# Decoder step on one core: indexer of blocks 1 to 3 moved into the feed-forward tiles of the block before, its search split by tile, waits into linear attention and down projection shortened

## The chip, the cores and the metric

One core of a Trainium2 chip runs the whole program. The metric is the device time of one execution in microseconds (us). Each core has a matrix engine (PE in the profile), a vector engine (DVE), an activation engine (ACT), a general engine (POOL) and a queue that issues DMA transfers (SP). They run side by side and wait for each other by semaphores; within one engine, instructions run in the order in which they are written.

## What is computed

One layer of a decoder, for a prompt of 2048 tokens and 64 sample tokens. Each token is normalised and projected once; the projection is split among an attention group with an indexer, and a gated linear attention group. The indexer decides which 256 earlier keys each query keeps.

```python
def one_block(args):                       # 128 queries
    dots = einsum('bqhd,bsd->bqhs', iqs, idx_keys)          # 8 indexer heads
    score = einsum('bqh,bqhs->bqs', iws, relu(dots))
    score = where(key_pos <= tp, score, -inf)
    _, sel = lax.top_k(score, topk)                          # topk = 256
    ...                                                      # softmax attention over sel, 8 heads
def residual_block(x, attn_o, gla_o, w_out_l, ffn_g, wg, wu, wd):
    x = x + concatenate([attn_o, gla_o]) @ w_out_l
    h = rmsnorm(x, ffn_g)
    u = silu(h @ wg) * (h @ wu)
    return x + u @ wd
```

## The kernel before

The 2048 prompt tokens are four blocks of 512 (0 to 3), each of four tiles of 128 queries (tiles 0 to 15); block 4 is the 64 sample tokens. `SCHED` lists the phases, and each engine walks through that list with code of its own for each phase. The kinds are P (projection, 25 weight tiles), G (gated linear attention), I (indexer), A (attention), F (output projection, norm and feed-forward). Before, the list runs

```python
for b in range(1, NBLK + 1):
    SCHED += [("P", b), ("G", b), ("I", b), ("F", b - 1), ("A", b)]
```

so that the feed-forward of block b-1 stands between the indexer and the attention of block b. The text below calls the time from the last PE matmul of G(b) to the first attention head of A(b) stretch b (b = 1, 2, 3).

**Weights.** Every 128-column weight tile comes as float32 by a DMA of SP, and is split into two float16 halves in one of four places of `ring`: ACT writes the high half (`highs`), DVE or POOL the low half (`lows`). PE multiplies with three matmuls per 128 rows (`three`). Eight tiles of the output projection (O), 44 of gate and up (U) and 32 of down (D) make one F phase. `first_tiles` splits the first four tiles of the next P or F phase during the phase before.

**Indexer.** `IU` numbers the units: one unit is one query tile, one chunk of up to 512 keys and one head. For each, PE makes two matmuls into a PSUM bank, ACT applies relu in place, DVE adds the weighted result to the scores of that tile. There are 64, 96 and 128 units in blocks 1, 2 and 3. In the I phase they pass through eight banks.

**Search.** DVE finds for every query the value of the 256th largest score by building it bit by bit, `STEPS` = 32 steps. A step (`search_step`) counts for each tile how many scores reach the candidate (one instruction over the whole row of scores), then updates the candidates of all tiles with two small instructions, `miss` and `cand`. `end_search` follows: a last count, and six instructions on every chunk of up to 512 keys that write a mask. Before, `start_search` and all 32 steps for the four tiles of block b run on DVE in F(b-1), some of them ahead of the norm (`early_steps`). In block 0, tiles 2 and 3 (`LATE_TILES`) are searched between the heads of A(0) instead (`late_picks`).

**Norm between O and U.** After each O tile ACT copies the result out, POOL adds it to `X`, ACT squares it, PE sums the squares; then ACT and DVE form the root, ACT applies the gain, DVE scales, ACT writes the high half of `H`, POOL the low half, and PE starts U when all eight pieces are there (`f_h`).

**Attention.** A(b) takes 32 heads in turn (four tiles of eight). PE makes logits in three banks, DVE adds the mask and takes the maximum, ACT exponentiates, PE turns and multiplies with the values, DVE scales. DVE masks the first head after all that it has in F(b-1), since its instructions run in order.

## Time and profile before

| | us |
|---|---|
| median of three runs (lowest, highest) | 3982.67 (3956.91, 3987.89) |
| the profiled execution | 3957.66 |
| its span, first to last instruction | 3955.8 |

The profile is of one execution, close to the lowest of the three runs. All busy times and moments below are inside its span. The mean granted PE clock of the execution is 0.905 of full speed.

### The profile page before, as it was taken

What the parts mean: (1) busy time and instruction counts of PE and PEld (TensorE: products, weight loads), DVE (VectorE), ACT (ScalarE), POOL (GpSimd) and SP (SyncE); (2) the same over time, 40 slices, a digit from 0 to 9 for tenths busy, and PEclk for the clock granted to TensorE, in tenths of its full rate; (3) what the DMA queues carried; (4) which work ended last, traced back from release to release, by engine and by line L of the source; (5) the groups of instructions that cost most, each with busy time, mean ns of one, the idle gap of its engine ahead of it and who ended that gap; (6) DMA issues with size and microseconds to landing.
All of it is one profiled execution on the core that took longest, in us unless ns stands there. A gap on an engine that the chain in (4) does not pass through costs nothing.

```text
span 3955.8 us, 57198 instructions
## 1 busy us (share of the span) xinstructions
PE 3279.1 (83%) x19950; PEld 1835.4 (46%) x19950; DVE 2144.8 (54%) x3923; ACT 1794.8 (45%) x2668; POOL 1719.9 (43%) x1292
## 2 busy tenths in 40 slices
PE   4972597799989978899989968799879866999865
PEld 1452345244447452344476532344367742444355
DVE  3625763799115638999244658899944421100155
ACT  0332233555445336554464346554355514554355
POOL 2014202578655024676542033676621014776434
PEclk9995699899999999899999999899989867999866
DMA  2211031223321311232210301232210253232366
GB/s 85 88 32 40 4 101 40 64 90 101 88 77 44 99 37 59 75 101 83 77 65 22 94 27 54 70 106 86 79 35 1 84 164 101 90 105 84 101 195 219
DMA packets 112067, 313.08 MB, mean 79 GB/s; under 512 B 14034, under 2 KB 20514, under 8 KB 111746
## 3 DMA queue, kind: packets, MB, share of 16 engines
q1 hardware_dynamic: 111874, 310.63, 25.2%
q8 instruction: 106, 1.74, 0.2%
q14 instruction: 87, 0.71, 0.1%
HBM read 296.35 MB, written 14.24 MB: 79 GB/s over the span
## 4 chain that ended last, share of the span: by engine, by line
PE 59%; DVE 17%; issue 7%; ACT 5%; DMA 4%; POOLq 3%; POOL 2%; DVEq 2%; SPq 1%; ACTq 0%
PE bank L585 15%; PE bank L587 15%; PE bank L586 15%; DVE spare L1340 7%; PE bank L835 5%; PE bank L824 3%; DVE scores L1573 2%; DVE ring L1308 1%; DMA kT<-in_w_gu 1%; ACT ring L998 1%; DVE R L1627 1%; ACT bank L1138 1%; POOL H L1902 1%; PE bank L810 1%; DVE miss L1343 1%
## 5 line engine op out<-in xcount | busy, mean ns | idle before, releaser
L585 PE MATMUL bank<-H,ring 128*128 128x512 f16 (+2 forms) x2560 | 855.6, 351 | 129.4 <-POOL H L1902 78.1
L586 PE MATMUL bank<-H,ring 128*128 128x512 f16 (+2 forms) x2560 | 855.9, 351 | 0.0
L587 PE MATMUL bank<-H,ring 128*128 128x512 f16 (+2 forms) x2560 | 855.3, 351 | 0.0
L1340 DVE TENSOR_SCALAR_CACHE_REDUCE spare<-scores,cand 128x640 uint8<-128x640 f32 (+4 forms) x448 | 662.5, 1479 | 43.5 <-issue 3.6
L1750 POOL TENSOR_TENSOR ring<-raw,ring 128x1024 f16<-128x1024 f32 (+1 forms) x252 | 487.9, 1941 | 289.9 <-ACT raw L1000 284.5
L998 ACT ACTIVATE ring<-raw 128x1024 f16<-128x1024 f32 (+2 forms) x356 | 348.9, 980 | 390.3 <-PE bank L587 143.9
L585 PEld LDWEIGHTS bank<-H,ring 128*128 128x128 f16 (+1 forms) x2560 | 259.8, 102 | 393.7 <-issue 128.6
L587 PEld LDWEIGHTS bank<-H,ring 128*128 128x128 f16 (+1 forms) x2560 | 261.0, 103 | 246.9 <-issue 8.7
L586 PEld LDWEIGHTS bank<-H,ring 128*128 128x128 f16 (+1 forms) x2560 | 260.2, 102 | 243.3 <-issue 7.4
L1627 DVE CUSTOM_DVE_ANT_0 R<-bank,scores 128x512 f32<-128x512 f32 (+3 forms) x256 | 140.8, 592 | 382.7 <-PE bank L812 373.0
L585 PE MATMUL bank<-R,ring 128*128 128x512 f16 (+1 forms) x880 | 299.0, 355 | 36.7 <-POOL R L1923 25.9
L1260 ACT ACTIVATE mixA<-bank 128x512 f32<-128x512 f32 (+1 forms) x220 | 114.5, 520 | 463.2 <-PE bank L587 463.0
L835 PE MATMUL bank<-vtok,R 128*128 128x128 f32 x2176 | 282.5, 286 | 23.7 <-DVE R L1640 22.2
L586 PE MATMUL bank<-R,ring 128*128 128x512 f16 (+1 forms) x880 | 298.9, 355 | 0.0
L587 PE MATMUL bank<-R,ring 128*128 128x512 f16 (+1 forms) x880 | 298.5, 355 | 0.0
L835 PEld LDWEIGHTS bank<-vtok,R 128*128 128x128 f32 x2176 | 270.6, 202 | 27.1 <-issue 21.4
L1308 DVE SCALAR_TENSOR_TENSOR ring<-raw,ring 128x1024 f16<-128x1024 f32 x104 | 135.3, 1305 | 253.2 <-ACT ring L998 252.2
L1174 ACT ACTIVATE R<-bank 128x512 f32<-128x512 f32 (+3 forms) x320 | 156.8, 530 | 194.3 <-PE bank L824 193.8
L1000 ACT ACTIVATE raw<-raw 128x1024 f32<-128x1024 f32 (+1 forms) x252 | 237.6, 943 | 0.0
L998 ACT ACTIVATE ring<-kT 128x1024 f16<-128x1024 f32 (+2 forms) x189 | 181.1, 963 | 115.9 <-PE bank L587 66.2
L810 PE MATMUL bank<-kT,q 128*128 128x256 f16 (+3 forms) x384 | 128.2, 339 | 123.8 <-DVE mx L1627 94.7
L824 PE MATMUL bank<-cst,R 128*128 128x128 f32 x1088 | 165.6, 290 | 66.9 <-ACT R L1163 63.7
(296 smaller groups left out, 5966.0 us busy)
## 6 DMA issues: line engine op xcount, KB each, us to landing
raw<-in_w_gu SPq DMA_DIRECT2D x132, 512.0 KB, 3.6
raw<-in_w_in SPq DMA_DIRECT2D x104, 512.0 KB, 3.6
kT<-in_w_gu SPq DMA_DIRECT2D x88, 512.0 KB, 3.8
raw<-in_w_d SPq DMA_DIRECT2D x48, 384.0 KB, 3.2
X<-in_xT SPq DMA_DIRECT2D x8, 2048.0 KB, 9.0
raw<-in_w_d SPq DMA_DIRECT2D x48, 320.0 KB, 3.3
raw<-in_w_out SPq DMA_DIRECT2D x24, 512.0 KB, 3.5
kT<-in_w_d SPq DMA_DIRECT2D x32, 384.0 KB, 3.3
```

Of the source, the lines that this page charges most:

```text
L585: mm(o, lhs[0], rhs[0], start=first, stop=False)
L586: mm(o, lhs[0], rhs[1], start=False, stop=False)
L587: return mm(o, lhs[1], rhs[0], start=False, stop=last)
L810: mm(bank[n % 3][:, 0:kn], q[:, h, cq:cq + 128], kT[:, h // 4, 0, k0:k0 + kn], start=True, stop=False)
L824: last = nc.tensor.transpose(bank[3 + n % 2][:, 128 * (t % 4):128 * (t % 4) + 128], lg[:, u % 2, 128 * t:128 * t + 128], ident)
L835: last = mm(bank[5 + u % 2][:, 0:128], pT[:, u % 2, t, :], vtok[:, t, :], start=(t == 0), stop=(t == i))
L998: last = A(ring[:, n % 4, 0, 0:cols], whole[:, 0:cols], ACT.Copy, scale=W_UP)
L1000: last = A(whole[:, 0:cols], whole[:, 0:cols], ACT.Copy, scale=W_UP)
L1308: v.scalar_tensor_tensor(ring[:, n % 4, 1, 0:cols], raw_at(n)[0][:, 0:cols], W_UP, ring[:, n % 4, 0, 0:cols], ALU.mult, ALU.subtract).then ...
L1340: v.tensor_scalar(flags[:, 0:128 * (i + 1)], row_of(i), cut_at[:, i % 4:i % 4 + 1], None, ALU.is_ge, ALU.add, accum_out=tally[:, i % 4:i % ...
L1627: v.tensor_tensor_reduce(lg[:, u % 2, k0:k0 + kn], bank[n % 3][:, 0:kn], m, 1.0 / Q_SCALE, OUTSIDE, ALU.add, ALU.max, mx[:, u % 2, c:c + 1 ...
L1750: g.tensor_tensor(ring[:, n % 4, 1, 0:cols], raw_at(n)[0][:, 0:cols], ring[:, n % 4, 0, 0:cols], ALU.subtract).then_inc(S("w_split"), 1)
```

## The change

The indexer units of blocks 1 to 3 no longer have a phase of their own (`SCHED` keeps I for blocks 0 and 4). F(0), F(1) and F(2) become "woven": each of their weight tiles, O and U, is a slot, and from the second slot on PE puts four units into each slot, one after every second group of 128 rows (`dots_for`), through banks 0 to 3; O now uses banks 4 to 6. ACT makes their relus in the same slots (`relus_for`), DVE their adds (`adds_for`). F starts on PE as soon as its part of G has ended; ACT, DVE and POOL no longer wait there for the ends of all engines.

DVE now searches by groups: two pairs of tiles in blocks 1 and 2, and tile 12, tiles 13 and 14, tile 15 in block 3. `search` yields one count or one update at a time, and the loop over the U slots places them among the adds by a credit. A group may start when its units are five slots old. Of tile 15 only 8 steps (`LATE_STEP`) run in F(2); the other 24 and its `end_search` stand between the heads of A(3).

In a woven F, DVE adds O straight from PSUM to `X` and splits low halves of O tiles 4 to 7 and U tiles 0 to 3; the first four O tiles are split at the end of P (`p_ahead`). DVE applies the gain and the root in one instruction, and POOL releases each of the eight low halves of `H` by itself. `X` is loaded in F, after the end of G on PE. Stores of `o_v` and `o_ik` move into P. Some buffers in `R` change places, since the indexer's queries must now outlive O and most of U.

The waits: G on PE starts when the last projected piece is copied; D on PE waits at first only for the gated pairs that its first three tiles read. Loops over U in woven phases are written out.

```diff
-EARLY_NS = 38000
-LATE_TILES = [2, 3]
+LATE_TILES = [2, 3, 15]
+LATE_STEP = 8
+SLOT_US, UNIT_PE_US, UNIT_DVE_US = 5.2, 0.43, 0.85
...
-            SCHED += [("P", b), ("G", b), ("I", b), ("F", b - 1), ("A", b)]
+            SCHED += [("P", b), ("G", b)] + [("I", b)] * (b == NBLK) + [("F", b - 1), ("A", b)]
...
+        I_NEXT = [{u: min(n0 + 4 * max(u, 0), n1) for u in range(-1, KT + 36)}
+                  for n0, n1 in ((sum(i < 4 * b for i, _, _ in IU), sum(i < 4 * b + 4 for i, _, _ in IU))
+                                 for b in range(1, NBLK))]
+        def i_slot(b, slot):
+            return range(I_NEXT[b][slot - 1], I_NEXT[b][slot]) if slot < KT + 36 else range(0)
+        def p_ahead(b):
+            return len(TILES) + (4 if b and woven(b - 1) else 0)
...
+            def dots_for(b, slot, k):
+                for n in list(i_slot(b, slot))[k // 2:k // 2 + k % 2]:
+                    i, c, h = IU[n]
+                    k0, kn = score_chunks(i)[c]
+                    cq = 128 * (i % 4)
+                    pe.wait_ge(S("i_added"), n - 3)
+                    mm(bank[n % 4][:, 0:kn], iq[:, h, cq:cq + 128], ikT[:, 0, k0:k0 + kn], start=True, stop=False)
+                    mm(bank[n % 4][:, 0:kn], iq[:, h, cq:cq + 128], ikT[:, 1, k0:k0 + kn], start=False, stop=True
+                       ).then_inc(S("i_dots"), 1)
...
+                elif kind == "G" and b < NBLK:
+                    pe.wait_ge(S("p_copied"), out_counts(b, len(P_UNITS) - 1)[0])
+                elif kind == "F" and woven(b):
+                    pe.wait_ge(S("g_state"), 8 * (b + 2))
+                    pe.wait_ge(S("g_oc"), 4 * (b + 2))
...
+                            if s == 0:
+                                pe.wait_ge(S("f_h"), KT * b + k + 1)
...
-                    pe.wait_ge(S("u_pair_free"), 2 + NF * (b + 1))
+                    pe.wait_ge(S("u_pair_free"), 2 + NF * b + D_BLOCKS[-1][0])
                     with pe.Fori(0, KT // 2) as i:
                         for r in range(2 * ND):
+                            if r == ND - 1:
+                                pe.wait_ge(S("u_pair_free"), 2 + NF * (b + 1))
...
+            def search(b):
+                t = list(tiles_of(b))
+                groups = [t[0:2], t[2:4]] if b < NBLK - 1 else [t[0:1], t[1:3], t[3:4]]
+                for tiles in groups:
+                    done = max(n for n, u in enumerate(IU) if u[0] == tiles[-1]) + 1
+                    yield done, 0
+                    dve.wait_ge(S("i_diag"), tiles[-1] - 1)
+                    late = b == NBLK - 1 and tiles[-1] in LATE_TILES
+                    for n in range(LATE_STEP if late else STEPS):
+                        for i in tiles:
+                            count_kept(i)
+                            if i != tiles[-1]:
+                                yield done, 128 * (i + 1) / 960 + 0.3
+                        set_bit(tiles, n)
+                        yield done, 128 * (i + 1) / 960 + 0.8
+                    if not late:
+                        end_search(tiles)
+                        yield done, sum(128 * (i + 1) / 960 * 6 for i in tiles)
...
+                if kind == "F" and woven(b):
+                    start_search(tiles_of(b + 1))
+                    dve.wait_ge(S("x_in"), 16 * x_loads(nph))
+                    for dt in range(KT):
+                        adds_for(b, i_slot(b, dt))
+                        dve.wait_ge(S("products"), base["O", b] + dt + 1)
+                        v.scalar_tensor_tensor(X[:, dt, :], bank[4 + dt % 2][:, :], 1.0 / (W_UP * M_UP), X[:, dt, :],
+                                               ALU.mult, ALU.add).then_inc(S("o_added"), 1)
+                        lows(base["O", b] + dt + 4)
...
+                    for s in range(2 * NF):
+                        units = list(i_slot(b, KT + s))
+                        for n in units or [None]:
+                            if n is not None:
+                                adds_for(b, [n])
+                                credit += UNIT_PE_US - UNIT_DVE_US
+                            credit = min(credit + SLOT_US / max(len(units), 1), 3.0)
+                            while credit > 0 and I_NEXT[b][min(KT + s - 5, KT + 35)] >= ready:
+                                ready, cost = next(picks, (10 ** 6, 0))
+                                credit -= cost
+                    for _ in picks:
+                        pass
```

On PE, behind G(2), the order before: L751 is the last of G, L768 and L770 are the two matmuls of a unit.
```order
L751 MATMUL bank<-H,cst 128x512 x3
L768 MATMUL bank<-ikT,R 128x512 [waits g_root,end_pool,g_state,end_dve,i_added,end_act,end_pe]
L770 MATMUL bank<-ikT,R 128x512
L768 MATMUL bank<-ikT,R 128x512 [waits i_added]
L770 MATMUL bank<-ikT,R 128x512
```
All 96 units of block 2 stood here in one run, and F(1) came behind them. On PE, in the second slot of F(1), the order now: L606 to L608 multiply an O tile, L627 and L628 are the two matmuls of a unit.
```order
L606 MATMUL bank<-mixA,ring 128x512 [waits g_root]
L607 MATMUL bank<-mixA,ring 128x512
L608 MATMUL bank<-mixA,ring 128x512
L627 MATMUL bank<-ikT,R 128x512 [waits i_added]
L628 MATMUL bank<-ikT,R 128x512
L606 MATMUL bank<-mixA,ring 128x512
```
The wait for `i_added`, which DVE gives when it has added a unit, now stands between the weight tiles' own matmuls.

On DVE, where the search of block 2 starts, the order before: L1573 are adds, L1340 counts, L1343 and L1346 the update.
```order
L1573 SCALAR_TENSOR_TENSOR scores<-bank,iw,scores 128x512 [waits i_relu] x7
L1333 MEMSET cand 128x4 [waits end_pool,end_dve,stored,end_act,end_pe]
L1340 TENSOR_SCALAR spare,tally<-scores,cand 128x1152
L1340 TENSOR_SCALAR spare,tally<-scores,cand 128x1280
L1340 TENSOR_SCALAR spare,tally<-scores,cand 128x1408
L1340 TENSOR_SCALAR spare,tally<-scores,cand 128x1536
L1343 TENSOR_SCALAR miss<-tally 128x4
L1346 SCALAR_TENSOR_TENSOR cand<-miss,cand 128x4
```
All adds were done by then, and one update served four tiles. On DVE, at the same place, the order now: L1489 and L1491 are adds, L1435 counts, L1448 and L1451 the update.
```order
L1489 TENSOR_SCALAR scores<-bank,iw 128x384 [waits i_relu]
L1435 TENSOR_SCALAR spare,tally<-scores,cand 128x1152 [waits i_diag]
L1435 TENSOR_SCALAR spare,tally<-scores,cand 128x1280
L1448 TENSOR_SCALAR miss<-tally 128x2
L1451 SCALAR_TENSOR_TENSOR cand<-miss,cand 128x2
L1491 SCALAR_TENSOR_TENSOR scores<-bank,iw,scores 128x384 [waits i_relu]
L1435 TENSOR_SCALAR spare,tally<-scores,cand 128x1152
L1491 SCALAR_TENSOR_TENSOR scores<-bank,iw,scores 128x384 [waits i_relu] x2
```
A step now serves two tiles, so that a block needs 64 updates (72 in F(2)) where it had 32; in the whole program 288 stand where 160 stood.

On DVE in A(3), between the masks of two heads (now L1779 and L1782, with L1788 and L1792 for the scaling): a step of tile 15 stands where nothing stood.
```order
L1782 TENSOR_REDUCE nmax<-mx 128x1
L1788 RECIPROCAL rden<-den 128x1 [waits a_pv]
L1792 TENSOR_SCALAR R<-bank,rden 128x64
L1435 TENSOR_SCALAR spare,tally<-scores,cand 128x2048
L1448 TENSOR_SCALAR miss<-tally 128x1
L1451 SCALAR_TENSOR_TENSOR cand<-miss,cand 128x1
L1779 ISA R,mx<-bank,scores 128x512 [waits a_logits,a_exp,a_pT]
```
The next head's mask has to wait behind the step.

## Rows read from the trace of the kernel before

**Rows 1.** The page, part 1: busy time, share of the span, instructions.
```profile
PE 3279.1 (83%) x19950; PEld 1835.4 (46%) x19950; DVE 2144.8 (54%) x3923; ACT 1794.8 (45%) x2668; POOL 1719.9 (43%) x1292
```

**Rows 2.** Stages of stretch 1: window, length, busy time of each engine, PE clock.
```profile
665.40:718.80 53.40, 35.23 (x130) 9.67 (x130) 37.13 (x58) 40.49 (x77) 38.77 (x15) 0.84 0.24 77
...
718.80:764.70 45.90, 45.90 (x203) 20.94 (x204) 39.52 (x77) 21.27 (x29) 24.15 (x15) 1.00 0.27 81
...
764.70:788.20 23.50, 3.43 (x7) 0.69 (x6) 15.56 (x22) 15.51 (x24) 13.97 (x10) 0.59 0.13 43
...
788.20:1018.60 230.40, 230.40 (x1056) 103.81 (x1056) 199.64 (x297) 118.09 (x138) 175.15 (x106) 0.99 0.30 93
...
1023.70:1140.20 116.50, 116.43 (x528) 52.15 (x528) 0.00 (x0) 44.54 (x63) 68.58 (x51) 0.98 0.33 92
```

**Rows 3.** The same for stretch 2: G's end to O, then F(1).
```profile
1453.30:1531.00 77.70, 54.67 (x193) 15.55 (x194) 61.14 (x90) 59.62 (x110) 38.80 (x15) 0.87 0.19 59
...
1531.00:1952.80 421.80, 395.90 (x1792) 177.56 (x1792) 335.22 (x420) 200.07 (x255) 283.98 (x185) 0.96 0.29 87
```

**Rows 4.** Stretch 3: to O, F(2), its end to the first mask, A(3).
```profile
2323.60:2428.70 105.10, 72.83 (x258) 18.38 (x258) 85.17 (x122) 78.00 (x142) 38.79 (x15) 0.92 0.15 45
...
2428.70:2850.10 421.40, 396.22 (x1792) 177.66 (x1792) 383.15 (x399) 200.04 (x255) 284.37 (x185) 0.96 0.29 87
...
2850.10:2882.20 32.10, 1.39 (x7) 0.52 (x6) 28.90 (x46) 0.60 (x1) 3.92 (x4) 0.57 0.00 0
...
2882.20:3128.40 246.20, 223.33 (x1690) 186.07 (x1690) 101.41 (x406) 142.53 (x219) 47.32 (x70) 0.96 0.05 15
```

**Rows 5.** DVE by line and shape: count, busy us, mean ns.
```profile
L1573 DVE SCALAR_TENSOR_TENSOR scores<-bank,iw,scores 128x512 f32<-128x512 f32 x196 | 147.1, 750 | 19.1 <-ACT bank L1138 1.3
...
L1308 DVE SCALAR_TENSOR_TENSOR ring<-raw,ring 128x1024 f16<-128x1024 f32 x104 | 135.3, 1305 | 253.2 <-ACT ring L998 252.2
...
L1340 DVE TENSOR_SCALAR_CACHE_REDUCE spare<-scores,cand 128x2048 uint8<-128x2048 f32 x32 | 75.1, 2346 | 3.1
...
L1340 DVE TENSOR_SCALAR_CACHE_REDUCE spare<-scores,cand 128x640 uint8<-128x640 f32 x32 | 28.1, 879 | 2.9
```

**Rows 6.** Update `miss`: U of F(1), U and D of F(2), A(0).
```profile
L1343 DVE TENSOR_SCALAR miss<-tally x27: 169/548/2134, 1601.2 to 1814.0; 128x4 int32<-128x4 f32 x27
...
L1343 DVE TENSOR_SCALAR miss<-tally x23: 169/1046/1052, 2501.0 to 2726.2; 128x4 int32<-128x4 f32 x23
...
L1343 DVE TENSOR_SCALAR miss<-tally x6: 169/218/1224, 2736.5 to 2784.5; 128x4 int32<-128x4 f32 x6
...
L1343 DVE TENSOR_SCALAR miss<-tally x64: 152/154/155, 320.3 to 450.1; 128x1 int32<-128x1 f32 x64
```

**Rows 7.** Windows inside `end_search`: in U of F(0), in D of F(2).
```profile
935.60:1004.60 69.00, 69.00 (x321) 31.28 (x320) 66.12 (x57) 38.32 (x45) 59.71 (x34) 1.00 0.31 97
...
2796.10:2850.10 54.00, 54.00 (x251) 24.28 (x249) 51.41 (x51) 19.09 (x27) 38.70 (x24) 1.00 0.34 98
```

**Rows 8.** The norm of F(0) in order of time: start, length, engine, line.
```profile
765.21 1.05 ACT L998 ACTIVATE ring<-raw 128x1024 f16<-128x1024 f32 x1
...
771.82 0.69 DVE L1296 TENSOR_TENSOR R<-R 128x512 f32<-128x512 f32 x1 [8.19 <-ACT R L972]
...
774.62 7.78 DVE L1604 TENSOR_TENSOR R<-R 128x512 f32<-128x512 f32 x8
...
777.28 10.58 POOL L1902 TENSOR_TENSOR H<-R,H 128x512 f16<-128x512 f32 x8 [7.88 <-ACT H L1249]
```

**Rows 9.** POOL by line and shape: low halves, and the end of G.
```profile
L1750 POOL TENSOR_TENSOR ring<-raw,ring 128x1024 f16<-128x1024 f32 x156 | 336.4, 2158 | 177.3 <-ACT raw L1000 176.9 <-POOLq L1960 0.4
...
L1740 POOL TENSOR_TENSOR mixG<-mixG,H 128x2048 f32<-128x2048 f32 x4 | 18.1, 4527 | 0.6
```

**Rows 10.** The last mask instruction of each head of A(3).
```profile
L1630 DVE TENSOR_REDUCE nmax<-mx x32: 156/157/159, 2884.5 to 3113.4; 128x1 f32<-128x4 f32 x16, 128x1 f32<-128x5 f32 x16
```

**Rows 11.** From the last U tile to the first D tile of F(3).
```profile
3588.40:3593.50 5.10, 0.02 (x1) 0.00 (x0) 0.00 (x0) 1.85 (x3) 3.98 (x4) 0.84 0.28 77
```

302 lines of the change are left out of this document (193 added, 109 removed).

## Prediction

> **What bounds the kernel now.** I read the busy shares first [rows 1]: PE has 83%, so no other engine carries the whole, and a gain must come from time in which PE idles or runs slowly. The stage windows show where that is. In each of the three stretches, F itself is PE without gaps (U and D busy to 99% and more [rows 2]), but ahead of it stands the time from G's end to the first O matmul: 53.4, 77.7 and 105.1 us [rows 2, 3, 4], in which PE is busy for 35.2, 54.7 and 72.8 us, at clocks of 0.84 to 0.92, and DVE for 37.1, 61.1 and 85.2. Dots, relus and adds take turns there. Behind D, stretches 1 and 2 go straight on, but stretch 3 has 32.1 us in which PE is nearly idle (1.4 us) and DVE busy (28.9) [rows 4]: the search of block 3 ends that much after D. So DVE already sets the end of stretch 3; whoever gives DVE more work in F pays there. With the 0.9 us from D to the first head, the stretches measure 475.7, 500.5 and 558.6 us.
>
> A(3) is bound by PE (223 of 246.2 us busy, DVE 101.4 [rows 4]); masks of its 32 heads come 7.4 us apart on average [rows 10].
>
> **The sum's basis.** Everything is worked against the profiled execution's 3957.7 us; the median of the runs is 25.0 above it, and the forecast adds that back.
>
> **Dots in F.** One matmul of 512 columns costs 0.218 us in U (230.4 us by 1056 [rows 2]). Blocks 1, 2 and 3 have 53,248, 86,016 and 118,784 columns of dots: 22.7, 36.7 and 50.7 us on PE, in place of the 53.4, 77.7 and 105.1 ahead of O. If nothing else waited, the saving is 30.7, 41.0 and 54.4.
>
> **Norm.** From O's end to U's first matmul 23.5 us pass [rows 2], and U's first tile takes 5.2 more (230.4 by 44). POOL's eight low pieces start 12.6 us after O's end and last 10.6 [rows 8]. PE now takes each piece as it comes, so that U's first tile ends just behind the last; without ACT's copy ahead of X and with the gain and the root in one, I let the pieces start 4 us sooner (an estimate; half or twice that moves the sum by 2 to 4 each time): 20 us until U's first tile is done, instead of 28.7. From U to D 5.1 us pass [rows 11]; D now waits for its first pairs alone, and its start at half clock (mean 0.98 of 116.5 [rows 2]) goes, too: D 114.5.
>
> **The search's pieces.** A count takes 0.879 us for 640 keys and 2.346 for 2048 [rows 5]: 1.04 ns per further key, and 0.10 for the gap. An add takes 0.75 [rows 5] plus 0.09. The update is the disputed price. Its `miss` takes 0.17 us when free, and up to 2.1 beside POOL [rows 6]; in U of F(2) half of them take over 1.0. From the 27 and 23 steps there (8.2 and 10.2 us each) less the counts, the whole update comes to 1.3 us in U; to about 0.7 in D (median of `miss` 0.22 [rows 6]); and to 0.5 with POOL at rest. Lower bound: 0.5 everywhere; upper: both small operations held in turn, 2.2. I take 1.2, 0.7 and 0.5, since the rows are of the same pair of operations beside the same POOL work. There are 288 updates now for 160. `end_search` is priced by windows of its own: 69.0 us for 3328 keys in U, less 5 of counts, is 9.8 per 512 keys [rows 7]; likewise 7.7 in D, and some 4 where DVE works alone (46 instructions, six a piece, in 32.1 us [rows 4]).
>
> A rule of the Trainium skill (page "SBUF — State Buffer", section "Who interferes with whom") fits this: an operation with two SBUF inputs, or one in a two-port mode, waits for GpSimd operations, and a tensor_scalar that also writes out its accumulator does not; the counts are indeed constant here [rows 5]. The same rule speaks against the change at O: the low halves of O tiles 4 to 7 have two SBUF inputs and now stand beside POOL's end of G, whose operations take 4.5 us [rows 9]. If each waits for one, O is 18 us longer per stretch, where I take 2. By the page "VectorE: DVE Perf Modes", section "Mode 2×_2P", a single column has no two-port mode; `miss` with one column took 0.152 to 0.155 us 64 times in A(0) [rows 6], so in one-tile groups only `cand` could be held: 40 updates cheaper by some 0.25 us, 10 us off the sum.
>
> **Stretch 1.** O 45.9 + 8.7 of dots (28 units) + 2 of waits + 20 norm + 43 tiles by 5.24 + 14 of dots + D 114.5 + 1 = 431. DVE's search ends about 405 after G by the prices above, so PE sets the end: −45.
>
> **Stretch 2.** By the same sum D ends at 445, with some 5 us in which PE waits for adds behind counts at 450. DVE starts the search at U's tenth tile, 133 after G's end. Tiles 8 and 9: 32 steps of 3.16 + 1.2 = 139, with 26 of adds between: 298; `end_search` 4.75 pieces by 9.8, 50 with its counts: 347. Tiles 10 and 11: a step has 3.69 of counts; 23 steps by 4.4 until D's end, 9 by 4.2: 487; `end_search` 5.75 pieces by 4 and 3.5 of counts: 513. Before 500.5; with 4 for a first head at half clock (as behind stretch 3's idle, 0.57 [rows 4]) **+17**. The dots are hidden, but the two groups' 64 updates and the later start take what was won: DVE takes PE's place as the bound.
>
> **Stretch 3.** Search starts at 108 (U's sixth tile). Tile 12: 32 steps by 3.2 = 102, with 64 us of adds: 274; that is more than the 137 us of the 20 slots in which dots remain, so PE waits there for adds, 19 us, and U ends at 363, D at 478. `end_search` 35: 309. Tiles 13 and 14: 9 steps by 5.8 in U, 23 by 5.2: 482; `end_search` 34: 516. Tile 15: 8 steps by 2.9: 539 against 558.6: **−19**.
>
> **A(3).** 24 steps of 2.95 and `end_search` of 19 now run there: 90 us of DVE work, for which DVE has 145 us of idle time [rows 4]. But DVE stands in each head's chain. Bounds: 0 (all in idle time) and 90. A step of 2.9 delays a mask only if the mask's logits are there earlier; PE is 91% busy, so I take 0.5 us for most of the heads, 3 where the low half of a weight tile falls in the same gap (four heads), and 15 for the last head's masks of `end_search`: **+33**.
>
> **Waits.** U to D in F(3) and F(4), about 5 us each [rows 11]: **−10**. G of blocks 1 to 3 can start sooner on PE, but the same POOL work ends it, and P's last low half (1.3 on DVE, 2.2 on POOL [rows 5, 9]) comes later behind the four extra O splits: **+7**.
>
> Sum: −45 + 17 − 19 + 33 − 10 + 7 = −17: 3941 on the profile's basis, **3966** on the median's. A measurement of this kernel tells about 1%, 40 us, from no change.
>
> **Rivals.** *The waits for POOL shrink* (faster). If the updates cost 0.5 and `end_search` goes at 4 to 5 per piece, DVE ends with D in stretches 2 and 3: −38 and −71 there, where the dots' savings and the norm's add up; with A(3) at +33 the total is −124: 3858. For it: POOL loses work of U in the woven F (four low halves go to DVE), and counts alone fill much of DVE; some `miss` take 0.17 even in U [rows 6]. Against: the medians of `miss` [rows 6], and that is busy for 60 of 69 us in U [rows 7]. A chance of 0.33, with what lies between.
>
> *Each update waits twice for POOL* (slower). Place: the two-tile and one-tile updates in U. If `miss` and `cand` are both held, as the 2.1 us maximum has it [rows 6], an update costs 2.2: +1.0 on 73 updates of stretches 2 and 3, and on 44 of stretch 1, where 25 of slack go first: +92, total +75: 4033 on the profile's basis, 4058. It decides from +0.23 us per update (slower than before) and +0.75 (slower by over 1%). Against: a held `miss` ends as POOL's operation ends, and `cand` follows before the next begins. 0.14.
>
> *A(3) takes the whole 90* (slower). If each of the 24 steps delays its head, +57 against my sum: 4022. It decides from 0.7 us per step beyond what I take (slower than before; 17 by 24); at 2.4 it is 1%. 0.09, since DVE is 41% busy there.
>
> The change may also not do what it says: if PE waits in U for adds behind every count, U's tiles stretch to DVE's pace and D is late; this is in stretch 3's 19 us, and would be +20 in stretch 2; it lies inside the forecast's range.
>
> **How the numbers follow.** Forecast 0.44 (own range 3925 to 4005), faster rival 0.33, the two slower ones 0.23. The range runs from the no-wait sum, 3860, to the A(3) rival, 4020; beyond lie about 0.2. Faster by over 1% (below 3943): the rival and a tenth of the forecast's share, 0.36; slower by over 1% (above 4022): 0.17; the rest 0.47.
>
> **What the next profile would show.** Right: in stretches 2 and 3 PE idle for 40 to 60 us between D's last matmul and the first head, with DVE busy; none in stretch 1, 430 us long; `miss` in U still near 1 us; heads of A(3) some 8.4 us apart. The faster rival: `miss` near 0.2 and heads right behind D. The slower: `cand` as long as `miss`. Wrong beyond these: O or the norm longer than 60 and 24 us, since POOL or ACT then set the pace of the dots' slots, or G delayed by the low halves at P's end.

## The result, and the profile after

The changed kernel takes 4005.7 us (median of four runs, 4002.9 to 4018.8), the kernel before beside it 3972.1 (four runs): the median of the ratios of all pairs is 1.0098, with an interval of 1.0061 to 1.0135. Faster by 17 us was forecast; it is slower by 34. The profiled execution took 4002.9 us; its span is 4000.7 against 3955.8, 45 us more, since the profile of before is of one of its shorter executions. The first row of its page answers to [rows 1]: PE has as much to do as before, DVE 161 us more.

```profile
PE 3274.2 (82%) x19950; PEld 1877.7 (47%) x19950; DVE 2305.7 (58%) x4243; ACT 1701.0 (43%) x2557; POOL 1621.3 (41%) x1232
```

I cut both traces at the same five marks: P's last matmul, G's last matmul, the `nmax` instruction that closes a block's first mask (now L1782), the last matmul of A(3), the end of the span. Between them lie the terms of the forecast:

| | forecast | measured (before, after) |
|---|---|---|
| four G, from P's last matmul | +7 | +42.8 (181.0, 223.8) |
| stretch 1, to the first mask | −45 | −41.5 (481.5, 440.0) |
| stretch 2 | +17 | +28.2 (506.3, 534.5) |
| stretch 3 | −19 | −11.7 (560.8, 549.1) |
| A(3), from the first mask | +33 | +37.7 (243.9, 281.6) |
| behind A(3): F(3), F(4) | −10 | −10.5 (827.4, 816.9) |
| sum | −17 | +45.0 (the span: +44.9) |

The stage windows of the changed kernel, from O of stretch 1 on, answer to [rows 2 to 4] and [rows 11]. Their columns: window, length, busy time of PE, PEld, DVE, ACT and POOL, PE clock, DMA share, GB/s.

```profile
691.20:748.30 57.10, 54.87 (x259) 25.56 (x260) 38.85 (x41) 27.62 (x46) 32.78 (x8) 1.00 0.36 120
748.30:759.70 11.40, 2.83 (x6) 0.72 (x6) 8.05 (x11) 5.57 (x9) 1.65 (x2) 0.91 0.15 46
759.70:1010.40 250.70, 246.90 (x1129) 110.66 (x1130) 210.30 (x359) 127.77 (x171) 180.36 (x117) 0.98 0.27 86
1010.20:1124.40 114.20, 114.17 (x529) 51.55 (x527) 85.65 (x125) 46.40 (x66) 75.10 (x54) 1.00 0.35 98
1445.50:1897.80 452.30, 431.37 (x1984) 193.69 (x1984) 367.36 (x474) 224.78 (x324) 288.13 (x180) 0.99 0.29 89
1897.80:1979.80 82.00, 1.95 (x9) 0.75 (x9) 74.65 (x123) 0.60 (x1) 4.97 (x5) 0.52 0.00 0
2353.40:2821.60 468.20, 446.22 (x2048) 199.52 (x2048) 394.86 (x480) 241.93 (x356) 289.29 (x180) 0.99 0.28 86
2821.60:2902.30 80.70, 2.80 (x11) 0.90 (x12) 73.71 (x117) 0.60 (x1) 4.98 (x5) 0.53 0.00 0
2902.30:3183.90 281.60, 226.34 (x1687) 189.99 (x1685) 179.37 (x521) 142.74 (x219) 45.93 (x68) 0.91 0.04 13
...
3643.20:3757.10 113.90, 113.90 (x528) 51.47 (x526) 0.00 (x0) 46.39 (x66) 72.67 (x54) 1.00 0.29 82
```

Rows 1 to 4 are stretch 1: O is 57 us, U starts 11.4 later where 23.5 passed, D follows U without a gap at full clock (so does D of F(3), the last row). Rows 5 and 6 are stretch 2, 7 and 8 stretch 3: from G to D's end PE is busy for 95%, and 452 and 468 us are what the forecast had (450, 478). Then PE stands for 82 and 81 us at half clock while DVE is busy for 75 and 74. In row 9 A(3) takes 282 us where 244 passed from its first mask on. PE has the same matmuls and 3 us more of busy time, and DVE's busy time has gone up by 78.

What the forecast had next to nothing for is G. Windows from P's last matmul to G's last, blocks 1 to 3, the kernel before:

```profile
620.60:665.40 44.80, 29.75 (x209) 23.54 (x208) 13.13 (x40) 7.66 (x15) 2.69 (x2) 0.96 0.00 1
1408.40:1453.30 44.90, 29.82 (x209) 23.23 (x208) 13.14 (x40) 7.67 (x15) 2.69 (x2) 0.96 0.00 1
2277.90:2323.60 45.70, 30.64 (x209) 24.06 (x208) 13.13 (x40) 7.66 (x15) 2.69 (x2) 0.93 0.00 0
```

and the changed kernel:

```profile
624.80:691.10 66.30, 49.82 (x209) 38.70 (x208) 14.44 (x42) 8.60 (x16) 2.69 (x2) 0.54 0.00 1
1393.30:1445.40 52.10, 35.37 (x209) 27.02 (x208) 14.44 (x42) 8.60 (x16) 2.69 (x2) 0.80 0.00 1
2296.50:2353.20 56.70, 39.42 (x209) 30.35 (x208) 14.44 (x42) 8.60 (x16) 2.69 (x2) 0.73 0.00 0
```

The same 209 matmuls, DVE two instructions more and POOL none, but PE's clock is 0.54, 0.80 and 0.73 of full speed. It falls to 0.50 (1.2 GHz) 3 to 4 us behind P and stays there for 61, 17 and 27 us; before, it fell 3 to 6 us behind P and came back after 3 to 7. The middle of G(1), the same 182 matmuls, before and in the changed kernel:

```profile
625.30:659.04 33.74, 24.75 (x182) 21.07 (x182) 11.07 (x35) 3.71 (x9) 0.00 (x0) 0.95 0.00 1
...
631.70:682.90 51.20, 42.96 (x182) 35.51 (x182) 11.10 (x35) 3.71 (x9) 0.00 (x0) 0.50 0.00 1
```

The timeline of G(1)'s beginning, ACT, DVE, POOL and PE (start, length, what ended the idle time ahead):

```profile
624.84 0.60 ACT L1170 ACTIVATE R<-bank 128x512 f32<-128x512 f32 x1 [3.82 <-PE bank L608]
625.33 1.05 ACT L1059 ACTIVATE ring<-raw 128x1024 f16<-128x1024 f32 x1
626.28 0.19 ACT L1170 ACTIVATE iw<-bank 128x32 f32<-128x32 f32 x1
...
626.41 1.23 DVE L1405 SCALAR_TENSOR_TENSOR ring<-raw,ring 128x1024 f16<-128x1024 f32 x1 [4.13 <-ACT ring L1059]
...
627.88 1.80 POOL L1959 MEMSET X<- 128x2048 f32 x1 [52.25 <-DVEq L1882]
629.62 0.95 POOL L1960 MEMSET R<- 128x1024 f32 x1
...
626.52 0.44 PE L719 MATMUL bank<-cst,X 128*128 128x128 f32 x2 [1.72 <-ACT iw L1170]
626.89 0.97 PE L728 MATMUL bank<-scores,X 128*64 128x64 f32 x16
631.77 0.58 PE L738 MATMUL bank<-R 128*128 128x128 f32 x1 [3.91 <-DVE R L1650]
```

P's last matmul ended at 624.8. ACT makes the high half of the fourth O tile (L1059) ahead of the last projected piece (`iw`), so PE idles 1.7 us right behind P. The low half of that tile runs on DVE until 627.6, POOL's zeroing waits for DVE's end, and PE, which started G early, waits 3.9 us for what DVE makes behind the zeroing. So PE goes on 7.0 us behind P's end, where it was 4.7 in G(1) before: 2.2 us later, and the same in G(2) and G(3). Did these edits bring the clock down, or chance?

Last, the updates of stretch 2, beside F and behind it, then of U and D in stretch 3 (count, shortest, median, longest in ns):

```profile
L1448 DVE TENSOR_SCALAR miss<-tally x51: 169/411/1932, 1585.8 to 1895.2; 128x2 int32<-128x2 f32 x51
L1451 DVE SCALAR_TENSOR_TENSOR cand<-miss,cand x51: 160/163/2005, 1587.8 to 1895.4; 128x2 int32<-128x2 int32 x51
L1448 DVE TENSOR_SCALAR miss<-tally x13: 169/169/608, 1899.4 to 1950.0; 128x2 int32<-128x2 f32 x13
...
L1448 DVE TENSOR_SCALAR miss<-tally x40: 153/154/571, 2467.5 to 2704.2; 128x1 int32<-128x1 f32 x32, 128x2 int32<-128x2 f32 x8
...
L1448 DVE TENSOR_SCALAR miss<-tally x20: 169/628/1644, 2709.2 to 2821.1; 128x2 int32<-128x2 f32 x20
```

`miss` waits here as in [rows 6], except with one column.

### The profile page after: what moved, and what is told of

Same layout as the page of the kernel before. It is cut to its first block, busy times and chain, and to the rows that moved or that the text cites. A ratio compares the mean times of both kernels' runs of the same rounds, so it can differ in the third digit from the quotient of the medians.

```text
span 4000.7 us, 56701 instructions
## 1 busy us (share of the span) xinstructions
PE 3274.2 (82%) x19950; PEld 1877.7 (47%) x19950; DVE 2305.7 (58%) x4243; ACT 1701.0 (43%) x2557; POOL 1621.3 (41%) x1232
## 4 chain that ended last, share of the span: by engine, by line
PE 53%; DVE 25%; issue 6%; DMA 4%; ACT 3%; POOLq 3%; DVEq 2%; POOL 2%; PEldq 0%; SPq 0%; ACTq 0%; PEld 0%
PE bank L606 12%; PE bank L607 12%; PE bank L608 12%; DVE spare L1435 11%; PE bank L870 5%; PE bank L859 2%; DVE cand L1451 2%; DVE scores L1491 2%; DVE miss L1448 2%; DVE ring L1405 2%; DMA kT<-in_w_gu 1%; DVE R L1779 1%; POOL H L2063 1%; ACT ring L1059 1%; DVE spare L1470 1%
## 5 line engine op out<-in xcount | busy, mean ns | idle before, releaser
L606 PE MATMUL bank<-H,ring 128*128 128x512 f16 (+2 forms) x2560 | 852.9, 350 | 104.3 <-POOL H L2063 52.9
L608 PE MATMUL bank<-H,ring 128*128 128x512 f16 (+2 forms) x2560 | 852.8, 350 | 0.0
L1435 DVE TENSOR_SCALAR_CACHE_REDUCE spare<-scores,cand 128x640 uint8<-128x640 f32 (+8 forms) x448 | 662.3, 1478 | 40.5 <-issue 0.9
L1902 POOL TENSOR_TENSOR ring<-raw,ring 128x1024 f16<-128x1024 f32 (+1 forms) x216 | 407.9, 1895 | 283.2 <-ACT raw L1061 277.5
L1059 ACT ACTIVATE ring<-raw 128x1024 f16<-128x1024 f32 (+2 forms) x356 | 348.7, 980 | 371.0 <-DMA raw<-in_w_d 150.8
L606 PEld LDWEIGHTS bank<-H,ring 128*128 128x128 f16 (+1 forms) x2560 | 257.9, 102 | 370.6 <-issue 101.2
L1405 DVE SCALAR_TENSOR_TENSOR ring<-raw,ring 128x1024 f16<-128x1024 f32 x140 | 198.9, 1424 | 307.7 <-ACT ring L1059 306.7
L608 PEld LDWEIGHTS bank<-H,ring 128*128 128x128 f16 (+1 forms) x2560 | 259.6, 102 | 246.1 <-issue 7.4
L606 PE MATMUL bank<-R,ring 128*128 128x512 f16 (+1 forms) x880 | 294.6, 350 | 14.6 <-DVE ring L1405 13.7
L607 PE MATMUL bank<-R,ring 128*128 128x512 f16 (+1 forms) x880 | 294.6, 350 | 0.0
L608 PE MATMUL bank<-R,ring 128*128 128x512 f16 (+1 forms) x880 | 294.6, 350 | 0.0
L2029 POOL TENSOR_TENSOR R<-scores,near_bias 128x256 f32<-128x256 f32 (+1 forms) x128 | 92.5, 725 | 455.5 <-DVE nmax L1782 222.0
L1075 ACT ACTIVATE bank<-bank 128x512 f32<-128x512 f32 (+3 forms) x288 | 151.3, 528 | 212.2 <-PE bank L628 212.2
L1779 DVE CUSTOM_DVE_ANT_0 R<-bank,scores 128x512 f32<-128x512 f32 (+3 forms) x256 | 140.9, 592 | 167.7 <-PE bank L847 160.8
L1491 DVE SCALAR_TENSOR_TENSOR scores<-bank,iw,scores 128x512 f32<-128x512 f32 (+3 forms) x252 | 172.4, 684 | 103.4 <-ACT bank L1075 89.6
L1059 ACT ACTIVATE ring<-kT 128x1024 f16<-128x1024 f32 (+2 forms) x189 | 181.0, 963 | 100.3 <-PE bank L608 58.2
```

The source lines that it names most:

```text
L606: mm(o, lhs[0], rhs[0], start=first, stop=False)
L607: mm(o, lhs[0], rhs[1], start=False, stop=False)
L608: return mm(o, lhs[1], rhs[0], start=False, stop=last)
L1059: last = A(ring[:, n % 4, 0, 0:cols], whole[:, 0:cols], ACT.Copy, scale=W_UP)
L1075: A(bank[n % 4][:, 0:kn], bank[n % 4][:, 0:kn], ACT.Relu, scale=1.0 / (I_UP * I_UP)).then_inc(S("i_relu"), 1)
L1405: v.scalar_tensor_tensor(ring[:, n % 4, 1, 0:cols], raw_at(n)[0][:, 0:cols], W_UP, ring[:, n % 4, 0, 0:cols], ALU.mult, ALU.subtract).then ...
```

## The experiments

Of the clock in G: theory A says that the low halves of O tiles at P's end keep it down; B, that PE's early start does; A1, that the idle time is the means, whoever makes it (against it A2, that the clock falls by G's own small matmuls, and A3, that an idle time costs its own length alone); J, that both edits undone give G back; K, that neither is to blame. Of the search: C says that `miss` and `cand` wait for POOL because of what they read; D, that a wait taken from one falls on the next; E, that the price of the updates is what lengthens stretch 2; F, that the early start outweighs it. Of A(3): H, that it is `end_search` in one gap. (Theories A, D and F have nothing to do with the phases of these letters.) All kernels but four are the changed one with edits; b1 to b4 are the kernel before with edits. "G in sum" is blocks 1 to 3 in the profile, from P's last matmul to G's last: 135.4 before, 175.1 in the changed kernel.

**e1, zeroing early.**
```diff
+                    if 0 < b < NBLK:          # POOL, at the end of its part of P
+                        pool.wait_ge(S("p_split"), NSPLIT * (b + 1))
+                        stored_before(pool, nph + 1)
+                        g.memset(khz, 0.0)
+                        g.memset(att, 0.0)
+                        pool.drain().then_inc(S("g_zeros"), 1)
```


> The changed kernel, with POOL's zeroing for G of blocks 1 to 3 moved into P (it waits there for the last split of P and for P's stores, and no longer for the ends of all engines). Theory A: in the changed kernel G is long (66.4, 52.2 and 56.9 us from P's last matmul to G's last on PE, where it was 44.8, 44.9 and 45.7) because the low halves of O tiles at P's end hold POOL's zeroing back, PE then idles 3.9 us behind its first matmuls of G, and its granted clock falls to half and comes back late. With the zeroing done early PE idles about 2 us there, and the three G should measure 42 to 47 us each; the total falls by 35 to 45 us. Theory B: PE's early start of G alone makes the clock fall (a short run of matmuls, then a wait); then the clock still falls to half in at least two of the three G, G stays over 50 us, and the total falls by under 15 us.

3986.7 us (3971 to 3993), ratio 1.0064 (1.0042 to 1.0087): 19 less than the changed kernel's median. G took 49.3, 45.2 and 63.5 us at clocks of 0.83, 0.92 and 0.54, 158.0 in sum: neither A's 42 to 47 each nor B's two of three over 50. PE now idles 1.7 us behind P and 1.1 behind its first matmuls, together no longer than before the change (0.9 and 2.6 in G(1)), and still the clock of G(3) was at half for 58 us. So the late zeroing is not what keeps the clock down, or not alone.

**e2, PE's old wait before G; x3, the same kernel timed.**
```diff
-                elif kind == "G" and b < NBLK:
-                    pe.wait_ge(S("p_copied"), out_counts(b, len(P_UNITS) - 1)[0])
```


> The changed kernel, with PE's old wait before G (for the ends of all engines in P), nothing else. Theory A (the late low halves at P's end hold the zeroing, and the clock falls in that idle time): PE starts its first matmuls of G some 3 us later, the zeroing stands where it stood, the clock still falls, and the three G keep about 66, 52 and 57 us in sum within 20. Theory B (PE's early short run of matmuls makes the clock fall): G goes back to 45 to 50 us each, the total falls by 25 us or more.

3999.0 us; G 52.1, 66.4 and 49.2, in sum 167.7. Without the early start the clock falls as with it: B falls.

> The changed kernel with PE's old wait before G, and the four O tiles split at P's end as the change has it (the same kernel as e2, now timed). Theory A (the late low halves keep the clock down): its G stay at 48 to 66 us in at least two blocks and its total is within 10 us of the changed kernel's 4006. Theory B: total under 3985.

3999.1 us (3992 to 4006), ratio 1.0083 (1.0061 to 1.0106). Its G, in windows like those above:
```profile
626.70:678.70 52.00, 35.84 (x208) 27.41 (x208) 14.44 (x42) 8.60 (x16) 2.69 (x2) 0.80 0.00 1
1380.60:1447.00 66.40, 50.74 (x209) 39.39 (x208) 14.44 (x42) 8.60 (x16) 2.69 (x2) 0.54 0.00 0
2299.10:2351.50 52.40, 35.86 (x209) 27.40 (x208) 14.45 (x42) 8.60 (x16) 2.69 (x2) 0.80 0.00 0
```
170.8 in sum, as A says.

**e3, O tiles split between G's tiles.**
```diff
+                            if p_ahead(b) > len(TILES):                        # ACT
+                                highs(base["P", b] + len(TILES) + t, "dve")
...
+                            if p_ahead(b) > len(TILES):                        # DVE
+                                lows(base["P", b] + len(TILES) + t)
```


> The changed kernel, with the first four O tiles split between the tiles of G (ACT and DVE, one a tile) and no longer at P's end. Theory A: POOL's zeroing starts again 1 us behind P's last matmul, the clock falls for 6 us at most, and the three G measure 45 to 52 us (1 to 2 us for each tile where DVE's low half delays the state, if it does); total -20 to -40 us. Theory B: the clock falls as in the changed kernel, as PE's early start is kept; G over 52 us each.

4019.0 us; G 61.7, 64.6 and 64.7, 191.0 in sum. A miss for A as I tried it: the splits now stood in G's own waits, and lengthened the idle times there (1.8 to 2.7 us at a tile's beginning where 1.2 were usual). It led to splitting at G's end instead:

**x1, O tiles split at G's end and PE's old wait; x2, split at G's end alone; x4, x1's second profile; x5, the changed kernel's second.**
```diff
                     A(oroot[:, :, 0:NT], ...).then_inc(S("g_root"), 1)
+                    for n in range(len(TILES), p_ahead(b)):
+                        highs(base["P", b] + n, "dve")
...
+                        for n in range(len(TILES), p_ahead(b)):   # DVE, behind the last state
+                            lows(base["P", b] + n)
```


> The changed kernel with both of its edits around G's beginning undone: PE waits for the ends of all engines in P as before, and the first four O tiles are split at G's end (which lets O start some 8 to 10 us later in each of the three stretches). Theory J: the two edits together keep the clock down in G; with both undone the three G are as before (44 to 46 us each), the total is that of the changed kernel less 20 to 40 us of G and plus 25 to 30 us of O: 3985 to 4010 us, spread under 12 us. Theory K: something else in the changed kernel does it (what ran before G), and the G of this kernel vary from 45 to 66 us as in the others, with a spread of the total of 15 us or more.

> The changed kernel with the first four O tiles split at G's end, and PE's early start of G kept. If the early start alone keeps the clock down (theory B), two or three of the G are over 52 us and the total is 15 to 35 us above that of the kernel with both edits undone. If the late low halves do it (theory A), the three G are 44 to 48 us and the two totals agree within 8 us.

> A second profile of x1 (both edits around G's beginning undone), since its times spread by 23 us although its profile has all G at 45 to 46 us. Theory J: G of blocks 1 to 3 again 44 to 47 us each (sum 132 to 141). Theory K: the sum is over 150, and the first profile was a lucky one.

> A second profile of the changed kernel itself. Theory J and A: the three G again sum to over 155 (175 in the first; 168 and 171 in the two profiles with the late low halves alone). If they sum to under 145, G's time in the changed kernel is chance, and no more than half of the 36 us is owed to the change.

G in sum: x1 136.2 and, a second time, 144.4; x2 144.2; the changed kernel again 167.6. x1's first profile, then x2's:
```profile
622.20:667.80 45.60, 30.55 (x208) 24.06 (x208) 13.16 (x40) 7.66 (x15) 2.69 (x2) 0.93 0.00 1
1384.10:1428.90 44.80, 29.77 (x208) 23.17 (x208) 13.16 (x40) 7.66 (x15) 2.69 (x2) 0.96 0.00 1
2291.20:2336.90 45.70, 30.62 (x209) 24.06 (x208) 13.15 (x40) 7.66 (x15) 2.69 (x2) 0.93 0.00 1
...
622.20:667.90 45.70, 30.61 (x208) 24.06 (x208) 13.16 (x40) 7.67 (x16) 2.69 (x2) 0.93 0.00 1
1384.00:1432.80 48.80, 33.96 (x209) 25.81 (x208) 13.15 (x40) 7.66 (x15) 2.69 (x2) 0.86 0.00 1
2297.80:2347.60 49.80, 34.93 (x209) 26.77 (x208) 13.16 (x40) 7.66 (x16) 2.69 (x2) 0.83 0.00 0
```
The first is the kernel before's G; two of x2's lie just over A's 48. The totals say little on it, 4026.1 (x1, 4011 to 4035) and 4022.9 (x2, 4018 to 4024): O starts 10.4 us later and waits for more splits, so that the first masks come 14.6, 11 to 16 and 20 to 26 us later, not the 8 to 10 that I had expected. Seven profiles with the late halves, in which G is otherwise as the change has it or has PE's old wait, are 152 to 175 (mean 165; the changed kernel twice, e2, x3, and e4 to e6 below); the three without them 136 to 144 (mean 142), with or without the early start: A, by some 24 us. But x1 and x2 move the high halves on ACT together with the low halves on DVE, and both stand in PE's waits at G's beginning: which of the two matters is not shown, only that the splits at P's end do. J's G holds in one of x1's two profiles and misses its range by 3 us in the other; its total (3985 to 4010) and its spread under 12 us are missed. x1's times spread by 23 us, which its two profiles (4011 and 4017) don't explain.

**e9 and b1, PE kept busy in G's first waits.**
```diff
+                if kind == "G" and b < NBLK:
+                    for _ in range(7):
+                        mm(bank[5][:, 0:TOK], H[:, 0, 0, 0:128], H[:, 0, 1, 0:TOK], start=True, stop=True)
...
+                            if t == 0:
+                                keep_busy(16)
```
`keep_busy(n)` is the same matmul n times; b1 has 4 and 11 in place of 7 and 16.

> The changed kernel; PE multiplies on in the idle time at the beginning of each G of blocks 0 to 3 (7 matmuls of 512 columns behind P's last one, 16 behind the first scores of G; their results are overwritten). Theory A1: what costs G its time is the fall of the granted clock in this idle time, and how late it comes back differs from one execution to the next. Then the four G run at clocks above 0.95 and measure 44 to 48 us each, and the total falls by 25 to 45 us and spreads less from run to run. Theory A2: the zeroing that comes late is itself what G waits for, and the clock falls in G for another reason (its own small matmuls): G keeps 50 to 66 us in two or more blocks, the total stays within 15 us.

3974.0 us (3964 to 3985), ratio 1.0020 (1.0003 to 1.0036): 32 us off. G of blocks 0 to 3:
```profile
232.10:276.70 44.60, 32.86 (x231) 24.19 (x231) 13.16 (x40) 7.66 (x15) 2.69 (x2) 1.00 0.00 1
620.20:668.40 48.20, 36.15 (x231) 25.11 (x231) 14.45 (x42) 8.59 (x16) 2.69 (x2) 0.93 0.00 1
1371.80:1417.20 45.40, 33.31 (x232) 24.03 (x231) 14.45 (x42) 8.60 (x16) 2.69 (x2) 1.00 0.00 1
2268.40:2317.10 48.70, 36.21 (x232) 25.10 (x231) 14.44 (x42) 8.60 (x16) 2.69 (x2) 0.93 0.00 1
```
With 23 matmuls more PE needs less time. The clock now holds from P through all four tiles; where it still is 0.93 it fell in the wait ahead of the last sums, in which nothing was filled yet. A2 falls; A1 holds, though these two blocks are just outside its 44 to 48 us and the spread of the runs (20 us) did not shrink.

> The kernel before, with the same filling (4 matmuls behind P's last, 11 behind the first scores of G). Theory A1: its clock falls only for some 4 to 6 us at G's beginning in the profile; filling it gives 0 to 4 us per G, total -0 to -15 us, and the runs that were some 25 us longer than the shortest should not occur. Theory A2: no change beyond 5 us. Either way the difference between the changed kernel filled and this one is the change without G's clock: by the stages of the two profiles it should be -5 to +10 us.

3954.7 us, ratio 0.9969 (0.9952 to 0.9987), nine of ten executions within 5.4 us where the kernel before spreads by 26 (the tenth, 8566.7 us, is left out; nothing explains it). So the filling takes most of that spread away; that it was G's clock which varied there is not shown, since the kernel before has one profile.

**b4, the kernel before with more idle time.** POOL zeroes `khz` three times.

> The kernel before with POOL zeroing G's first buffer three times in place of once in blocks 1 to 3 (3.6 us more of idle time for PE behind its first matmuls of G); nothing is filled. Theory A1 (a longer idle time there makes the clock fall, and once it has fallen in G it comes back late): at least two of the three G run at a mean clock under 0.85 and take 52 to 66 us, the total is 20 to 50 us above before and spreads by 15 us or more. Theory A3 (the idle time costs its own length alone, and what keeps the clock down in the changed kernel is something else): each G takes 48 to 50 us, the total 10 to 14 us more, the clock back to full within 8 us.

3970.6 us (3965 to 3978), ratio 1.0020 (1.0008 to 1.0031); G 49.5, 54.4 and 49.4 at 0.90, 0.81 and 0.90, 153.3 in sum. 10.8 of the 18 us are the idle time itself, 7 the clock, which came back after 10 to 14 us. That profile is of the longest of ten runs; their median is 9.5 us above before's, about the idle time alone: by the times A3 rather than A1. PE's wait behind its first matmuls, 6.6 us, is longer here than in the changed kernel (3.9), so the length of an idle time alone doesn't make the changed kernel's 168 to 175.

**e4, `miss` over three columns.**
```diff
-                v.tensor_scalar(miss[:, cols], tally[:, cols], TOPK - 0.5, ...
+                odd = cols if len(tiles) == 1 else slice(0, 3) if cols.start < 2 else slice(1, 4)
+                v.tensor_scalar(miss[:, odd], tally[:, odd], TOPK - 0.5, ...
```


> The changed kernel, with the first operation of every two-tile update (miss) taken over three columns in place of two; the third column's result is not used. Theory C: miss waits for POOL (median 0.41 to 0.63 us and up to 1.97 in U and D, 0.17 with POOL at rest) since an even number of columns lets it read through the ports that POOL uses; over three columns it takes 0.15 to 0.18 us always. If the waits of miss and of cand are independent, each two-tile update costs 0.3 to 0.45 us less: stretch 2 (61 such updates, 51 of them with F's work beside) ends 15 to 22 us sooner, stretch 3 (28 beside F) 8 to 12 us; total -25 to -30 us. Theory D: cand only meets the same POOL operation one instruction later, takes over the wait (median 0.16 to some 0.5 us), and stretches 2 and 3 move by less than 8 us each; total within 10 us. If miss keeps its long durations, the number of columns has nothing to do with it.

3987.5 us (3978 to 4011), less than the changed kernel since its G is shorter (152.3 in sum). First masks at 530.8 and 552.9, within 4 us of 534.5 and 549.1. `miss` of stretch 2 beside F:
```profile
L1449 DVE TENSOR_SCALAR miss<-tally x52: 169/170/1935, 1572.3 to 1881.0; 128x3 int32<-128x3 f32 x52
```
It still waits up to 1.9 us: three columns are held as two are, so the even number is not the reason.

**e5, `miss` in PSUM.**
```diff
-                v.tensor_scalar(miss[:, cols], tally[:, cols], ...
+                missed = miss if late else bank[3][:, 0:4].bitcast(I32)
+                v.tensor_scalar(missed[:, cols], tally[:, cols], ...
                 dve.drain()
-                v.scalar_tensor_tensor(cand[:, cols], miss[:, cols], ...
+                v.scalar_tensor_tensor(cand[:, cols], missed[:, cols], ...
```
The indexer's units then pass through three banks, and PE waits for n − 2 adds; `late` are the steps between the heads of A.

> The changed kernel, with the result of miss in the feed-forward kept in a PSUM bank (the units of the indexer then pass through three banks in place of four), so that neither operation of an update has two operands of its tensors in SBUF. Theory C: the waits for POOL belong to these operands and go: miss and cand take about 0.2 us each always, stretch 2 ends 35 to 45 us sooner (51 updates beside F at about 0.8 us of wait each), stretch 3 by 15 to 25; total -50 to -65 us apart from G. Theory D: any operation that DVE issues waits until POOL's has ended, whatever it reads: miss and cand stay as they are, stretches 2 and 3 within 8 us. With three banks PE may wait more for adds in U: up to 10 us in stretches 2 and 3 each.

3921.1 us (one run). `miss` of stretch 2, all 64; then `cand` of the 59 beside F:
```profile
L1449 DVE TENSOR_SCALAR bank<-tally x64: 162/164/165, 1572.5 to 1894.8; 128x2 int32<-128x2 f32 x64
...
L1452 DVE SCALAR_TENSOR_TENSOR cand<-bank,cand x59: 159/160/163, 1572.7 to 1874.2; 128x2 int32<-128x2 int32 x59
```
Not one waits. Windows from D's last matmul to the first mask in stretches 2 and 3:
```profile
1875.60:1924.70 49.10, 2.03 (x10) 0.80 (x10) 44.36 (x78) 0.60 (x1) 4.98 (x5) 0.54 0.00 0
...
2761.00:2818.00 57.00, 2.77 (x10) 0.88 (x11) 52.11 (x87) 0.60 (x1) 5.75 (x5) 0.55 0.00 0
```
First masks at 497.4 and 520.3 from G's end: 37 and 29 us sooner. C holds, D falls, and PE with three banks loses nothing (D ends 4 to 5 us sooner).

**e6, blocks 1 and 2 searched as one group.**
```diff
-                groups = [t[0:2], t[2:4]] if b < NBLK - 1 else [t[0:1], t[1:3], t[3:4]]
+                groups = [t] if b < NBLK - 1 else [t[0:1], t[1:3], t[3:4]]
```


> The changed kernel, with blocks 1 and 2 searched as one group of four tiles each (one update serves four tiles, as before the change; the search starts only when all units are in), block 3 as it is. If the price of the 64 updates is what makes stretch 2 long (theory E), 32 updates at 1.2 us go and end_search moves behind D, where a piece costs 4 us and not 10: DVE starts some 55 us later, but the first mask of A(2) stands at 500 to 515 us from G's end in place of 534. Theory F: the early start is worth more than the updates, the first mask comes at 540 to 560 us. Stretch 1 stays bound by D (433 us) by both.

First mask of A(2) at 517.8, 17 us sooner than with two groups, although the search starts later; stretch 1 436.0. E, just short of its range: 32 updates fewer, with `end_search` behind D where it is cheaper, are worth more than the early start; the two are not separated here. (3984.4 us, one run, G in sum 167.8.)

**c1, three things mended together.** e5's `miss`; 7, 16 and 10 matmuls in G's three gaps, from `q`; and `end_search` of tile 15 in chunks:
```diff
                             if ends:
-                                end_search([i])
+                                end_search([i], slice(ends - 1, ends) if b else slice(None))
```
In A(3) the steps stand in heads 0 to 18, one chunk of `end_search` in each of heads 19 to 22.

> The changed kernel with three things mended together, each in a stage of its own: miss in PSUM (as in e5), PE kept busy in three gaps of each G (7 matmuls behind P's last, 16 behind the first scores, 10 ahead of the last sums), and end_search of tile 15 cut into its four chunks, one in each of four heads of A(3) in place of all in one gap. Theory A1 gives four G of 44 to 47 us at a clock above 0.95; theory C first masks at 497 and 520 us from G's end in stretches 2 and 3; theory H (what A(3) pays is end_search in one gap, 28.2 us from mask to mask where 7.4 are usual, and not its 24 steps) gives 260 to 268 us from the first mask to A(3)'s end, where the changed kernel has 282. In sum 3880 to 3900 us. Its rival for A(3): DVE's work itself is exposed, and the four chunks cost 4 to 5 us each in their own heads: 278 to 285 us. Its rival for G: the clock falls at another gap, G over 48 us in two blocks or more.

3892.1 us (3882 to 3900), ratio 0.9831 (0.9816 to 0.9846): faster than both kernels. G of blocks 1 to 3, the two waits behind D, and A(3):
```profile
620.00:665.40 45.40, 35.48 (x242) 25.02 (x241) 14.42 (x42) 8.60 (x16) 2.69 (x2) 1.00 0.00 1
1367.10:1412.50 45.40, 35.47 (x242) 25.02 (x241) 14.43 (x42) 8.60 (x16) 2.69 (x2) 1.00 0.00 1
2223.70:2269.40 45.70, 35.44 (x241) 25.02 (x241) 14.44 (x42) 8.60 (x16) 2.69 (x2) 1.00 0.00 1
1859.50:1908.50 49.00, 1.96 (x9) 0.75 (x9) 44.31 (x77) 0.60 (x1) 4.98 (x5) 0.56 0.00 0
2731.30:2788.30 57.00, 2.75 (x10) 0.88 (x11) 52.10 (x87) 0.60 (x1) 5.72 (x5) 0.54 0.00 0
2788.30:3062.70 274.40, 227.32 (x1687) 190.98 (x1685) 179.66 (x521) 142.65 (x219) 45.95 (x68) 0.93 0.04 13
```
The clock never falls in G. A(3) takes 274 us: between H's 260 to 268 and its rival's 278 to 285. The 28.2 us from mask to mask at the old place of `end_search` are 8 now, but heads 0 to 18 carry 24 steps where 23 heads did, and are up to 3 us longer.

**b2, the kernel before with `miss` in PSUM and G filled; b3, filled, with the two shorter waits alone.**

> The kernel before, with the same PSUM bank for miss and the same filling of G (4, 12 and 10 matmuls). Only stretch 3 had its search end behind D there, so by theory C its first mask moves from 560 us to D's end, 526 to 535, and the total is 25 to 32 us under the filled kernel before: 3922 to 3932. If the change's moving of the indexer is worth what its PE time says, the mended changed kernel is 30 to 50 us faster than this one; if the waits for POOL were all that there was to gain, the two are within 10 us.

3937.7 us (3932 to 3942), ratio 0.9940 (0.9926 to 0.9954): 17 less than b1 (13, if each is taken against the kernel before timed beside it), where 25 to 32 were expected. The first mask of A(3) moved only from 560 to 552, since `end_search` still runs beside and behind D; the third filled gap gave 1.7 per G.

```diff
-                    pe.wait_ge(S("u_pair_free"), 2 + NF * (b + 1))
+                    pe.wait_ge(S("u_pair_free"), 2 + NF * b + D_BLOCKS[-1][0])
...
+                            if r == ND - 1:
+                                pe.wait_ge(S("u_pair_free"), 2 + NF * (b + 1))
```


> The kernel before with G filled (7, 16 and 10 matmuls) and the two shorter waits of the change alone: PE starts G when the last projected piece is copied, and D when the gated pairs of its first three tiles are there. By the trace of before, U to D takes 5 us in each of five F, and D starts at half clock for some 2 us: without that wait 25 to 33 us are saved against the filled kernel before (3955, some 3950 with the third gap filled too), so 3915 to 3930. The early start of G gives nothing beside (POOL's zeroing follows it anyway): G 43 to 46 us. Rival: the late tiles of D then wait for the same gated pairs, and the saving is under 10 us.

3928.3 us (3927 to 3933), ratio 0.9925 (0.9907 to 0.9943): 26 less than b1 (24 against the kernel before beside each), as U to D's 5 us in five F say. This part of the change is worth what it promises in the kernel before, too.

## Why the prediction was wrong

**The waits (+7 in the sum) is the step that failed.** It named the low half at P's end, gave its delay some 2 us in each of three blocks, and even listed G's delay among the signs of being wrong; what it put at nothing, without a reason, is the clock behind a longer idle time. The delay itself came out as priced: PE resumes 2.2 us later in each of the three G, 6.7 us together. But G of all four blocks grew by 42.8 us, of blocks 1 to 3 by 39.7, and the other 33 of these are matmuls at half clock. That is 36 of the 62 us between −17 and the profiles' +45. e9 and c1 show the means (keep PE busy and the time is gone), x1 to x5 what sets it off: with the splits at P's end G of blocks 1 to 3 is 152 to 175 us, without them 136 to 144, and PE's early start changes neither. Of the 39.7 us, 24 to 30 (the means' distance from each other, and from before's 135.4) are thus the change's doing by estimate, the rest this execution's; a G can fall by chance, too (56.9 us in block 0 of e4, which no edit reaches). What decides when the clock comes back stays open, and it is not the length of the wait: b4's is longer, and its clock was back after 10 to 14 us; e1's idle time is no longer than before, and in one G its clock stayed down for 58 us.

**Stretch 2 (+17, measured +28) and stretch 3 (−19, measured −12)**: the mechanism was right, DVE had become the bound and overhung D; one price was too low. The update in D was put at 0.7 us from the six `miss` of [rows 6], by their median of 0.22 us; their mean is 0.43, and `cand`, which in the kernel before's F(2) never took over 0.164 us, was taken as free. In the 19 steps between 1798.8 and 1897.5 a step took 5.2 us, 3.7 of them counts, so 1.5 an update; `miss` has a mean of 0.55 and `cand` 0.67 there (0.64 and 0.55 in D of F(2)). That is 19 by 0.8, some 15 us, more than all of the miss of stretch 2. In U the 1.2 was nearly right: from the first count to the last update of tiles 8 and 9 took 171 us where 165 were forecast. The slower rival, both operations held, holds in part: `cand` is held too (means of 0.55 in U and 0.67 in D of F(1)), but the two together take about 1.2 us in either, not 2.2.

The Trainium skill (page "SBUF — State Buffer", section "Who interferes with whom") has an operation of two SBUF inputs, or in a two-port mode, wait for GpSimd. Here e5 bears it out: with the result of `miss` in PSUM, `miss` no longer has both ends in SBUF and `cand` has one SBUF input, and the longest of 64 `miss` went from 1.93 to 0.165 us. The Trainium skill (page "VectorE: DVE Perf Modes", section "What auto-detection actually checks") counts equal dimensions of source and destination as well as even ones; e4's three columns, still held for 1.9 us, agree. With one column `miss` takes 0.153 to 0.155 us in all 32 updates of tile 12, as the prediction had it; `cand` then has a mean of 0.70 us, more than beside two columns, but the pair's 0.85 is still 0.37 under the two columns' 1.22 in U of F(1). Over 32 updates that is 12 us, near the 10 that I had offered (the two stand in different F, so this is an estimate).

**Right:** stretch 1 (−45, −41.5), bound by D; the dots' price on PE (O 57.1 where 56.6 stood, D's end at 452 and 468 for 450 and 478; PE waited 10 us less for adds in stretch 3); the norm and the U-to-D wait (−10, −10.5; b3); A(3) (+33, +37.7), and its parts: seven heads with other DVE work between their masks are 1 to 3 us longer (16 in sum), the steps in the others cost nothing, and `end_search` costs 28.2 − 7.4 = 21 where 15 stood. The low halves in O do wait for POOL (1.2 us undisturbed, up to 4.6 beside POOL's end of G, as that rule of the Trainium skill has it), but PE waited for them for 0.2 us only.

**The faster rival** needed the waits for POOL to vanish. They don't by themselves; e5 makes them, and then stretch 2 is 9 us under before and stretch 3 40, where the rival had 38 and 71: DVE still keeps A waiting for 49 and 57 us behind D, since the rival also asked for a cheaper `end_search`, which e5 does not touch.

With G filled, `miss` in PSUM and `end_search` spread, the change is worth something: c1's 3892 stands against 3928 for the kernel before with G filled and the short waits alone (b3), 36 us, and 3938 with `miss` in PSUM (b2). No run gives the kernel before all of these. b2's first mask of A(3) comes 7 us sooner than b3's (552 and 559 from G's end), so with both it would stand at some 3921 (an estimate), and some 29 us are left for moving the indexer and for spreading `end_search`, which gave 7 (A(3) 282 to 274).

## What to carry to other kernels

Price an idle time of PE at its length plus what may follow at half clock: waits longer by 2 us at a stage's beginning came with up to 21 us more here, and some twenty matmuls whose results are not used gave nearly all of it back. When a search or any chain of tiny instructions is split into smaller groups, count its fixed part anew, with the mean and not the median of the waits that it has beside the other engines' work, and look whether moving one small operand to PSUM takes the waits away. Before work goes into a busy stage, add up the engine that will carry it there, not the one that gets rid of it.

## What was not expected of the hardware

Once fallen at G's beginning, the granted clock stayed at half for 3 to 60 us under the same matmuls, and differed from one execution to the next by 14 us in the same block of the same kernel (66.3 and 52.1 us in G(1) of two profiles of the changed kernel). Executing 23 or 33 matmuls more made G shorter. A result of one or two numbers per partition, kept in PSUM instead of SBUF, brought the 136 updates of F(1) and F(2), each of two instructions that take 0.16 us undisturbed, from 126 us in sum to 44, and the first masks behind them 66 us forward.
